# Moving the d_v projection ahead of attention, and the low-rank gate projection into attention head 0

**Trace summary.** How to read it: one execution, slowest core, us unless ns; L and a number is a source line. 1 busy time by engine, 2 the same in 40 slices (tenths; PEclk the granted TensorE clock), 3 DMA queues, 4 the chain that set the end, 5 groups by cost and what they waited for, 6 DMA issues and landing times.

```text
span 1631.2 us, 20750 instructions
## 1 busy us (share of the span) xinstructions
PE 1535.8 (94%) x8167; PEld 688.8 (42%) x8167; DVE 530.1 (32%) x1071; ACT 355.8 (22%) x691; POOL 111.6 (7%) x141
## 2 busy tenths in 40 slices
PE   3999999999999999899999999869999999998996
PEld 3444545454545455444444455524333333332332
DVE  6746323232233223732222255553111111110110
ACT  4212322222223612311111133310111110110110
POOL 1000000000000000000000000100111111111111
PEclk9899899999999999899999999869999999999998
DMA  9940101010101011011130562348999999999993
GB/s 363 350 174 0 52 0 52 1 51 0 35 4 39 1 27 27 13 48 42 39 108 8 223 253 90 146 183 314 357 405 401 403 411 413 405 410 412 407 385 84
DMA packets 67885, 290.96 MB, mean 178 GB/s; under 512 B 11444, under 2 KB 36063, under 8 KB 52447
## 3 DMA queue, kind: packets, MB, share of 16 engines
q1 hardware_dynamic: 60912, 273.08, 42.2%
q0 software_dynamic: 6896, 16.79, 4.1%
HBM read 276.74 MB, written 20.45 MB: 182 GB/s over the span
## 4 chain that ended last, share of the span: by engine, by line
PE 87%; DMA 6%; DVE 3%; ACT 1%; issue 1%; SPq 0%; DVEq 0%; POOL 0%; ACTq 0%; POOLq 0%
PE PS L647 83%; DMA R<-in_expert_w 2%; DMA HT<-in_expert_w 2%; PE PS L1024 1%; DMA R<-in_ada_w 1%; DVE R L1389 1%; ACT R L1117 1%; PE PS L747 1%; PE PS L1046 1%; DVE R L1381 1%; DMA out_rows<-R 1%; PE PS L710 0%; DVE R L1385 0%; PE PS L968 0%; DVE R L1386 0%
## 5 line engine op out<-in xcount | busy, mean ns | idle before, releaser
L647 PE MATMUL PS<-R 128*32 128x512 f32 (+5 forms) x4136 | 770.1, 579 | 21.2 <-ACT R L1117 8.9
L647 PEld LDWEIGHTS PS<-R 128*32 128x32 f32 (+3 forms) x4136 | 267.8, 128 | 405.5 <-issue 385.1
L647 PE MATMUL PS<-R,HT 128*128 128x512 f32 (+1 forms) x768 | 342.4, 602 | 4.0 <-DVE HT L1386 3.3
L647 PE MATMUL PS<-HT,R 128*32 128x512 f32 (+2 forms) x1184 | 324.3, 608 | 4.9 <-DMA R<-in_expert_w 3.3
L1381 DVE TENSOR_TENSOR R<-R,PS 128x512 f32<-128x512 f32 (+1 forms) x96 | 72.7, 774 | 467.2 <-PE PS L647 467.2
L647 PEld LDWEIGHTS PS<-R,HT 128*128 128x128 f32 x768 | 145.3, 193 | 176.3 <-issue 175.0
L1117 ACT ACTIVATE R<-PS 128x512 f32<-128x512 f32 (+4 forms) x130 | 78.1, 609 | 434.5 <-PE PS L647 289.1
L647 PEld LDWEIGHTS PS<-HT,R 128*32 128x32 f32 (+1 forms) x1184 | 108.1, 134 | 142.5 <-issue 140.5
L647 PE MATMUL PS<-WK,R 128*32 128x512 f32 (+1 forms) x464 | 92.2, 593 | 0.0
L611 POOL DMA_INDIRECT out_rows<-R x40 | 57.6, 1440 | 321.3 <-DMA out_rows<-R 154.0
L1117 ACT ACTIVATE R<-PS,S,A 128x128 f32<-128x128 f32 x92 | 34.7, 457 | 188.8 <-PE PS L1024 188.8
(11 more groups left out here) (230 smaller groups left out, 859.0 us busy)
## 6 DMA issues: line engine op xcount, KB each, us to landing
R<-in_expert_w SPq DMA_DIRECT2D x67, 2048.0 KB, 27.0
HT<-in_expert_w SPq DMA_DIRECT2D x20, 2048.0 KB, 20.9
R<-in_ada_w SPq DMA_DIRECT2D x24, 1024.0 KB, 7.4
WK<-in_expert_w SPq DMA_DIRECT2D x9, 2048.0 KB, 28.8
R<-in_w_in SPq DMA_DIRECT2D x6, 2048.0 KB, 8.0
R<-in_w_in SPq DMA_DIRECT2D x16, 512.0 KB, 4.7
R<-in_x SPq DMA_DIRECT2D x2, 2048.0 KB, 11.0
R<-in_x SPq DMA_DIRECT2D x8, 512.0 KB, 4.0
```

The source lines that it names most:

```text
L647: return nc.tensor.matmul(o, l, r, start=a, stop=z)
```

**Old kernel.**

- median of 3 runs: 1632.92 us (1630.33 to 1633.29)
- the profiled execution: 1632.92 us, span 1631.2 us
- TensorE (PE) busy: 1535.8 us, 94% of the span
- VectorE, ScalarE, GpSimd busy: 530.1, 355.8, 111.6 us
- mean granted TensorE clock: 0.968
- granted clock, 160 to 180 us: 0.83
- granted clock, 180 to 200 us: 1.00
- granted clock, 200 to 220 us: 0.91

**Reference program.**

```python
shift1, scale1, gate1, shift2, scale2, gate2 = [mod[:, i, None, :] for i in range(N_MOD)]
h = rms_norm(x, norm1_g) * (1.0 + scale1) + shift1        # x: 1024 tokens x 1024
u = h @ w_in
(g_q, g_k, g_v, g_r, g_lr, d_q, d_k, d_v, gate_a, gate_b) = jnp.split(u, split_idx, axis=-1)
# diff_branch: 4 heads, each with two 64-wide queries and keys and 128-wide values
q = partial_rope(rms_norm(q.reshape(B, S, DIFF_HEADS, 2, DIFF_DH), q_g), cos, sin)
k = partial_rope(rms_norm(k.reshape(B, S, DIFF_HEADS, 2, DIFF_DH), k_g), cos, sin)
def one_block(args):                                      # blocks of 128 queries
    s = jnp.einsum('bhcqd,bhckd->bhcqk', q_blk, k) * scale
    s = jnp.where(key_idx[None, :] <= q_idx[:, None], s, NEG_INF)
    p = jax.nn.softmax(s, axis=-1)
    a = p[:, :, 0] - lam * p[:, :, 1]
    return jnp.einsum('bhqk,bhkv->bhqv', a, v)
# gla_branch: g_lr is 16 wide
log_a = jax.nn.log_sigmoid(g_lr @ alpha_up + alpha_b) / GLA_GATE_TAU
```

**Patch.** Section 2 (d_v) is projected right behind sections 0 and 1, and no longer inside head 0. The norms of q and k wait for all eight tiles: ScalarE reads sections 0 and 1, squares all tiles, takes one square root, and then reads section 2; VectorE sums all tiles, takes one reciprocal, and then scales and rotates tile by tile. The matmuls of the modulation come after section 2, with the rows of the gates last. The g_lr matmuls go from the two places around the transposes into head 0, two of the sixteen to each block; all use one PSUM bank (7). The later counts on two semaphores are adapted.

```diff
--- before.py
+++ after.py
@@ -518,8 +518,6 @@
             e.tensor_sub(suf[:, :], blk[:, :], tri[:, :]).then_inc(s["consts_done"], 1)
 
 
-            e.wait_ge(s["qk_sum"], 2 + NT)
-            e.memset(WK[0:32, 2048:3072], 1.0).then_inc(s["alr_ones"], 1)
             e.wait_ge(s["qT_done"], NT)
             e.wait_ge(s["kT_done"], NT)
 
@@ -529,6 +527,7 @@
                 e.tensor_copy(ks, kT[:, h, :]).then_inc(s["head_staged"], 1)
 
 
+            e.memset(WK[0:32, 2048:3072], 1.0).then_inc(s["alr_ones"], 1)
             with e.Fori(1, NH) as h:
                 stage_head(h)
 
@@ -679,27 +678,21 @@
 
             project(0, True)
             e.wait_ge(s["small_ld"], 16 * N_SMALL)
-            project(1)
+            with e.Fori(1, 3) as n:
+                project(n)
 
 
             e.wait_ge(s["ada_done"], 3 * KT)
-            for b, (g, o) in enumerate(((1, 0), (1, 512), (2, 1024), (2, 1536))):
-                mm(bank(4 + b), onesf[:, :], acc[:, g, o:o + 512])
-            e.wait_ge(s["proj_free"], NT + NT + 1)
+            e.wait_ge(s["proj_free"], 4 + 3 * NT)
             for j in range(KT):
                 mm(bank(0)[:, j:j + 1], acc[:, 1, 1024 + j:2048:KT], onesf[:, 0:1])
             for j in range(KT):
-                last = mm(bank(0)[:, 8 + j:9 + j], acc[:, 2, j:1024:KT], onesf[:, 0:1])
+                mm(bank(0)[:, 8 + j:9 + j], acc[:, 2, j:1024:KT], onesf[:, 0:1])
+            for b, (g, o) in enumerate(((1, 0), (1, 512), (2, 1024), (2, 1536))):
+                last = mm(bank(4 + b), onesf[:, :], acc[:, g, o:o + 512])
             last.then_inc(s["mods_ps"], 1)
 
-            def glr(half):
-                for k in range(KT):
-                    last = mm(bank(1 + 2 * half)[0:RANK, :], wlr[:, k, :], hT[:, k, half * 512:(half + 1) * 512],
-                              k == 0, k == KT - 1)
-                last.then_inc(s["glr_mm"], 1)
-
-            e.wait_ge(s["proj_free"], 4 + 2 * NT)
-            glr(0)
+
             e.wait_ge(s["gates_done"], 1)
             for t in range(NT):
                 e.wait_ge(s["rope_done"], t + 1)
@@ -710,11 +703,21 @@
                     last = nc.tensor.transpose(bank(4 + 2 * (t % 2) + h // NH)[:, (h % NH) * P:(h % NH + 1) * P],
                                                U[:, h // NH, t, (h % NH) * P:(h % NH + 1) * P], ident[:, :])
                 last.then_inc(s["qk_tr"], 1)
-            glr(1)
             e.wait_ge(s["mods_col"], 1)
 
 
 
+
+            def glr(i):
+
+                half = i // 4
+                if i == 4:
+                    e.wait_ge(s["glr_done"], 1)
+                for k in (2 * (i % 4), 2 * (i % 4) + 1):
+                    last = mm(bank(7)[0:RANK, :], wlr[:, k, :], hT[:, k, half * 512:(half + 1) * 512],
+                              k == 0, k == KT - 1)
+                if i % 4 == 3:
+                    last.then_inc(s["glr_mm"], 1)
 
             def section_tile(n, i):
                 e.wait_ge(s["w_ld"], 16 * (n + 1))
@@ -723,7 +726,7 @@
                     last = mm(bank(7), hT[:, k, i * P:(i + 1) * P], wring[:, n % 2, k, :], k == 0, k == KT - 1)
                 last.then_inc(s["proj_mm"], 1)
 
-            def attend(h, between, values_in=None):
+            def attend(h, between):
                 def scores(i):
                     if i == 0:
                         e.wait_ge(s["head_staged"], h + 2)
@@ -751,8 +754,6 @@
                 def weigh(i):
                     e.wait_ge(s["aT_done"], h * NT + i + 2)
                     e.wait_ge(s["att_o_done"], h * NT + i + 2)
-                    if values_in is not None:
-                        e.wait_ge(s["proj_free"], values_in + i)
                     for j in range(i + 1):
                         last = mm(bank(6)[:, 0:DV], attnT[i % 2][:, j * P:(j + 1) * P],
                                   U[:, 2, j, ds(h * DV, DV)], j == 0, j == i)
@@ -768,8 +769,8 @@
                         weigh(i - 1)
                 weigh(NT - 1)
 
+            attend(0, glr)
             e.wait_ge(s["glr_done"], 2)
-            attend(0, lambda i: section_tile(2, i), 4 + 2 * NT + 1)
             with e.Fori(1, NH) as h:
                 attend(h, lambda i: section_tile(h + 2, i))
 
@@ -1153,32 +1154,27 @@
             act(sincos[:, 0].rearrange("p t f -> p (t f)"), ang[:, 3, :], ACT.Sin)
             act(sincos[:, 1].rearrange("p t f -> p (t f)"), ang[:, 2, :], ACT.Sin).then_inc(s["rope_sin"], 1)
 
-            def read_section(n):
+            def read_section(n, col):
                 for t in range(NT):
                     e.wait_ge(s["proj_mm"], n * NT + t + 1)
-                    act(U[:, n, t, :], bank(t % 4), ACT.Copy).then_inc(s["proj_free"], 1)
-
-            read_section(0)
-            for t in range(NT):
-                e.wait_ge(s["proj_mm"], NT + t + 1)
-                act(U[:, 1, t, :], bank(t % 4), ACT.Copy).then_inc(s["proj_free"], 1)
-                e.wait_ge(s["proj_free"], 4 + NT + t + 1)
-                e.wait_ge(s["qk_sum"], t + 1)
-                act(junk[t % 2].rearrange("p (x n) -> p x n", x=2), U[:, 0:2, t, :], ACT.Square).then_inc(s["qk_sq"], 1)
-                e.wait_ge(s["qk_sum"], t + 3)
-                act(ssqk[:, 16 * t:16 * t + 16], ssqk[:, 16 * t:16 * t + 16], ACT.Sqrt, scale=1.0 / DK,
-                    bias=EPS).then_inc(s["sd_ready"], 1)
+                    act(R1[:, ds(col * NT + t * HW, HW)], bank(t % 4), ACT.Copy).then_inc(s["proj_free"], 1)
+
+            with e.Fori(0, 2) as n:
+                read_section(n, n * HW)
+
+            with e.Fori(0, NT // 2) as i:
+                for u in range(2):
+                    t = 2 * i + u
+                    e.wait_ge(s["proj_free"], 4 + NT + t + 1)
+                    e.wait_ge(s["qk_sum"], t + 1)
+                    act(junk[u].rearrange("p (x n) -> p x n", x=2), U[:, 0:2, t, :], ACT.Square).then_inc(s["qk_sq"], 1)
+            e.wait_ge(s["qk_sum"], 2 + NT)
+            act(ssqk, ssqk, ACT.Sqrt, scale=1.0 / DK, bias=EPS).then_inc(s["sd_ready"], 1)
+            read_section(2, 2 * HW)
             e.wait_ge(s["mods_ps"], 1)
             for b in range(4):
                 last = act(gate[:, b // 2, (b % 2) * 512:(b % 2 + 1) * 512], bank(4 + b), ACT.Copy)
             last.then_inc(s["gates_done"], 1)
-
-            def glr_read(half):
-                e.wait_ge(s["glr_mm"], half + 1)
-                e.wait_ge(s["alr_ones"], 1)
-                act(alrT[0:RANK, half * 512:(half + 1) * 512], bank(1 + 2 * half)[0:RANK, :], ACT.Copy).then_inc(s["glr_done"], 1)
-
-            glr_read(0)
             for t in range(NT):
                 e.wait_ge(s["qk_tr"], t + 1)
                 act(qT[:, :, t * P:(t + 1) * P], bank(4 + 2 * (t % 2)).rearrange("p (h t) -> p h t", h=NH),
@@ -1186,7 +1182,6 @@
 
             e.wait_ge(s["qT_done"], NT)
             act(qs, qT[:, 0, :], ACT.Copy).then_inc(s["head_staged"], 1)
-            glr_read(1)
 
 
             def attend(h, between):
@@ -1208,6 +1203,12 @@
                     act(attnT[i % 2][:, 0:(i + 1) * P], bank(4, 2)[:, 0:(i + 1) * P], ACT.Copy).then_inc(s["aT_done"], 1)
                     between(i)
 
+            def glr_read(i):
+                if i % 4 == 3:
+                    e.wait_ge(s["glr_mm"], i // 4 + 1)
+                    e.wait_ge(s["alr_ones"], 1)
+                    act(alrT[0:RANK, (i // 4) * 512:(i // 4 + 1) * 512], bank(7)[0:RANK, :], ACT.Copy).then_inc(s["glr_done"], 1)
+
             def section_read(n, i, dst):
                 e.wait_ge(s["proj_mm"], n * NT + i + 1)
                 act(dst, bank(7), ACT.Copy).then_inc(s["proj_free"], 1)
@@ -1221,7 +1222,7 @@
                 e.wait_ge(s["att_o_done"], h * NT + i - NT + 3)
                 ob_square(h - 1, i, junk[1])
 
-            attend(0, lambda i: section_read(2, i, U[:, 2, i, :]))
+            attend(0, glr_read)
             with e.Fori(1, NH - 1) as h:
                 attend(h, lambda i: section_and_square(h, i, R1[:, ds((1024 - 512 * h) * NT + i * HW, HW)]))
             attend(NH - 1, lambda i: section_and_square(NH - 1, i, gv_tmp[:, i, :]))
@@ -1498,18 +1499,21 @@
                     ada(g, j)
 
 
+            with e.Fori(0, NT // 2) as i:
+                for u in range(2):
+                    t = 2 * i + u
+                    e.wait_ge(s["qk_sq"], t + 1)
+                    v.tensor_reduce(ssqk[:, ds(t * 16, 16)], junk[u].rearrange("p (c d) -> p c d", d=DK),
+                                    AX.X, ALU.add).then_inc(s["qk_sum"], 1)
+            e.wait_ge(s["sd_ready"], 3)
+            v.reciprocal(rqk.rearrange("p t c -> p (t c)"), ssqk).then_inc(s["rs_ready"], 1)
+            e.wait_ge(s["rs_ready"], 3)
             e.wait_ge(s["rope_sin"], 1)
             pre = ropeb[:, 0:256]
             x1, x2 = (pre.rearrange("p (c d) -> p c d", d=ROPE)[:, :, HALF * j:HALF * (j + 1)] for j in range(2))
             prod = [ropeb[:, 256 + 128 * j:384 + 128 * j].rearrange("p (c d) -> p c d", d=HALF) for j in range(4)]
```

(20 more changed lines are left out.)

**Outcome.** New time over old: 1.0098, so slower.

The changed kernel took 1647.86 us, median of 4 runs (1646.98 to 1650.43); the kernel before took 1632.88 us beside it. The ratio is 1.0098, with a 95% interval of 1.008 to 1.0115: some 15 us slower. The profiled execution took 1649.38 us, its span is 1647.5 us.

What follows compares the result with a forecast made beforehand. TensorE was taken as the bound where the change acts. Head 0 idling of 13 us, less 4 before, plus 4 of new waits, made 13 us lost; perhaps 3 us for the clock came on top: 1649 us, 1640 to 1660.

Steps and rivals of the forecast that it cites:

- the 3 us added for a falling clock: In head 0, thinner after the change: a fall of the granted clock would add perhaps 3 us.
- TensorE's work is only moved and new idling counts: Projections to end of head 0: removed or moved TensorE work adds up to nothing; only new idling, 13 us lost, counts.
- deferring norm and rope costs nothing: Ahead of head 0: waiting for all eight tiles should cost nothing, since norm and rope run under the d_v projection.
- two bare waits of 4 us: Ahead of head 0: gate copies of ScalarE (2.06 us) and staging of q and k (about 2 us) stand bare.
- head 0 runs at its own latency of 49 us: Head 0: about 37 us for eight blocks, 6 for transposes and sums, 6 for the last block; TensorE works 36, idles 13.
- all 4 us of idling: Kernel before, from the projections to the end of head 0: TensorE idles for only some 4 us.
- the course of the chain: Each block of head 0: scores, maximum, exponentials, next scores; 2.27 us for the first block, 4.29 us for the fourth.
- The surcharge: Head 0: an estimated 6 us added for transposes and weighted sums that end after the exponentials.
- the delay reaches the end: Behind head 0: everything waits for this head, so its delay should reach the end of the kernel.

**Why the prediction was right, and where a step of it failed.**

The forecast was 1649 us, and the kernel takes 1647.86 us. The main cause is the one it named: attention head 0 lost its filler, the matmuls that hid its latency. That makes 8.1 of the 14.8 us by which the head ends later; another 4.1 us are new waits ahead of it. Before, a d_v projection tile of 7.1 us stood between the scores and the transposes of each block, and TensorE idled for 2.4 us in the head; after the change a g_lr group of 1.89 us stands there, and TensorE idles for 10.5 us. With four of the eight d_v tiles put back into head 0 the idle time was 2.4 us again, head 0 ended 8.5 us earlier, and the kernel took 1642.67 us.

That the total came so close (16 us forecast; 15.0 in the medians, 16.3 in the profiled execution) is in part luck. The head took 2.8 us longer than forecast, but TensorE's work in it 5.3 us longer, so that the idling came out too high; the 3 us added for a falling clock did not come; and in their place stand 1.8 us more of busy time, 0.8 us lost ahead of the change and 1.5 us lost near the end, which were not forecast.

Point by point:

- That TensorE's work is only moved and new idling counts: right. Its matmuls are the same 8167, and of the 14.8 us by which head 0 ends later, 12.2 are idle time (8.1 in the head, 4.1 ahead of it).
- That deferring norm and rope costs nothing: right. VectorE ends the last rotation at about 203.5 us, under the d_v projection, and the transposes, which begin at 233.69 us, wait for the gate copies alone.
- That two bare waits of 4 us open: right. They are 2.16 us for ScalarE's copies of the gates and 1.91 us for the staging of q and k, whose last copy on ScalarE ends 0.1 us before the head begins. With the gate rows moved ahead of the d_v projection the first was gone, and the kernel took 1645.31 us; what the second costs is read from its row alone. A third, of 0.78 us, for ScalarE's read of the last d_v tile, was not forecast.
- That head 0 runs at its own latency of 49 us, in which TensorE works 36 and idles 13: it took 51.8 us, with 41.3 us of work and 10.5 idle. The work was put too low: the g_lr groups take 16.8 us in the head, not 14, the first of them 3.58 us at a granted clock of 0.52, near the lower level of 1.2 GHz, and the head's own matmuls 24.5 us, not 22. The 22 came out because all 4 us of idling were taken off the head of the kernel before, in which 2.4 us lay: 80.7 us of work less 57 of d_v tiles leaves 23.7. So the idling was put 2.5 us too high.
- The step that failed is the course of the chain. The forecast took it over the exponentials to the next scores and added 6 us for the transposes and sums. In the trace the maximum is followed by VectorE's combination, then transposes, sum and scores of TensorE, and the exponentials are done before they are needed. With the combination put ahead of the maximum the head fell from 51.8 to 46.3 us (the kernel took 1645.96 us), and only then did the chain run over the exponentials. The surcharge stood for a path that it did not name.
- That a clock falling in the thinner head adds perhaps 3 us: it hardly fell there. The granted clock was 0.97 in head 0, against 0.98 before, and 0.96 from the end of the d_k projection to the end of head 0 in both kernels. TensorE's busy time rose by 1.8 us for the same work at that clock; 1 us of it, an estimate from the rows, is that at full clock the g_lr matmuls take 8 x 1.89 = 15.1 us in eight groups, and 2 x 7.04 = 14.1 us in two. The fall came only with no filler in head 0 at all: with the g_lr matmuls back around the transposes the clock in the head was 0.72, the head took 61.1 us, and the kernel took 1671.97 us. TensorE was busy 11.7 us longer on the work of the head than at the clock of 0.97. The Trainium skill, in "TensorE: Matmul & The Clock Gate", Part 1, says of this clock that "the default state is throttled, and activity releases the throttle"; the trace agrees, with 0.72 where 25 of 61 us were idle and 0.97 where 10.5 of 52 were.
- That the delay reaches the end: right. Heads 1 to 3 take 246.0 us in both, and the lag of 14.8 us at the end of head 0 is 14.7 us at the start of the experts (1094.82 against 1080.10 us).

**What to carry to other kernels.**

Independent matmuls that stand in the waits of a latency chain (steps on several engines, each waiting for the one before) were worth the waits they filled here, not their own length: gathering them in front kept the busy time nearly as it was and added the idle time of the chain. Before moving such filler, add up the chain of one step by the rows (here scores, maximum, combination, transposes, sum), in program order on each engine, and keep as much filler as covers it; here half of the tiles brought the idle time of the head back from 10.5 to its old 2.4 us, though at 1642.67 us the kernel stayed some 10 us slower than before. The Trainium skill, in "Perfetto Trace Analysis", Optimization Strategies, advises to optimize the engines that block the critical path when the matmul engine waits for them. Reordering two steps of VectorE was such a step: it took 5.5 us off the head, though the kernel's time, 1645.96 against 1647.86 us, does not stand clear of the runs' spread.

**What the runs showed of the hardware.**

- Taking 16.8 us of matmuls out of a stretch made it 9.3 us longer (51.8 to 61.1 us), since the granted clock fell from 0.97 to 0.72 and the matmuls of its chain slowed down: four transposes took 1.12 us instead of 0.66, and VectorE was busy for 23.7 us in both.
- Behind the 32 one-column matmuls of the modulation (7.5 to 7.8 us, busy throughout in the profile) the next group ran partly at the lower of the two clocks in every trace: the first g_lr half took 9.15 us at a granted clock of 0.77 before the change, against 7.04 us at 1.00 for the second; the gate rows took 5.46 us at 0.67 after it, and 3.60 us where they came behind a projection.
- The same stretch behind head 3 took 33.1 us at a clock of 1.00 in the kernel before, in the changed one and with the gate rows moved ahead of the d_v projection, and 36.4 us at 0.91 with the g_lr matmuls back around the transposes, with half of the d_v tiles back in head 0, and with the combination ahead of the maximum. What decides it was not found, and it can hide 3.3 us of a gain made earlier.
